# Head sums of all eight channel tiles in one 128x144 tile, spread back by matmul, in the RWKV preparation and gate

**Profiler page.** The page is one execution under the profiler, slowest core; times in us unless marked ns, Lnnn a source line. Parts: engine busy times, 40 slices in busy tenths (PEclk is TensorE's granted clock), DMA queues, the critical chain, the costliest instruction groups (busy, mean ns, idle before and its releaser), DMA issues.

```text
span 4089.3 us, 75760 instructions
## 1 busy us (share of the span) xinstructions
PE 3614.8 (88%) x32656; PEld 3245.4 (79%) x32656; DVE 1651.9 (40%) x2339; ACT 1323.5 (32%) x2108; POOL 376.2 (9%) x826
## 2 busy tenths in 40 slices
PE   5998999899888889999598299968999989989997
PEld 3997999788337679998488188847899969979996
DVE  2335442221451254423433944464544234354422
ACT  2224442223342134422423422212444222244422
POOL 1000000000451100000001033200000000000000
PEclk9998999899796689999699599957999989989997
DMA  4542224445003222244143000001222535412221
GB/s 158 152 146 65 82 81 134 122 124 166 4 1 103 83 59 82 82 124 132 62 125 97 11 16 19 17 26 54 62 82 81 153 90 154 124 57 81 81 79 49
DMA packets 450248, 349.97 MB, mean 86 GB/s; under 512 B 14653, under 2 KB 417101, under 8 KB 449597
## 3 DMA queue, kind: packets, MB, share of 16 engines
q1 hardware_dynamic: 439776, 308.58, 25.8%
q0 software_dynamic: 9616, 35.34, 2.8%
q10 hardware_dynamic: 608, 2.36, 0.2%
HBM read 333.44 MB, written 12.79 MB: 85 GB/s over the span
## 4 chain that ended last, share of the span: by engine, by line
PE 80%; DVE 10%; issue 3%; ACT 3%; POOL 2%; DMA 2%; POOLq 0%; ACTq 0%; DVEq 0%
PE ps L567 55%; PE ps L845 6%; PE ps L791 2%; PE ps L633 2%; PE ps L793 2%; PE ps L792 2%; PE ps L662 1%; PE ps L714 1%; PE ps L752 1%; PE ps L578 1%; DVE XMf L1777 1%; PE ps L590 1%; DVE DR L1825 1%; DVE XMl L1781 1%; PE ps L744 1%
## 5 line engine op out<-in xcount | busy, mean ns | idle before, releaser
L1531 DVE TENSOR_TENSOR SL<-raw,SH 128x1024 fp32r<-128x1024 f32 x408 | 500.3, 1227 | 1612.3 <-ACT SH L1136 1612.3
L1136 ACT ACTIVATE SH<-raw 128x1024 fp32r<-128x1024 f32 x408 | 432.3, 1060 | 1674.3 <-PE ps L567 1279.2
L567 PE MATMUL ps<-Uh,SH 128*128 128x288 f32 x3744 | 808.7, 298 | 2.6 <-DVE GP L1994 2.0
L567 PE MATMUL ps<-Uh,SL 128*128 128x288 f32 x3744 | 801.2, 296 | 0.0
L567 PE MATMUL ps<-Ul,SH 128*128 128x288 f32 x3744 | 801.1, 296 | 0.0
L567 PEld LDWEIGHTS ps<-Uh,SH 128*128 128x128 f32 x3744 | 601.6, 189 | 30.8 <-issue 27.8
L567 PEld LDWEIGHTS ps<-Ul,SH 128*128 128x128 f32 x3744 | 603.0, 189 | 0.0
L567 PEld LDWEIGHTS ps<-Uh,SL 128*128 128x128 f32 x3744 | 603.0, 189 | 0.0
L567 PE MATMUL ps<-Hh,SH 128*128 128x288 f32 x1792 | 394.2, 302 | 6.9 <-DVE SL L1531 4.5
L567 PE MATMUL ps<-Hh,SL 128*128 128x288 f32 x1792 | 384.3, 296 | 0.0
L567 PE MATMUL ps<-Hl,SH 128*128 128x288 f32 x1792 | 383.9, 296 | 0.0
(11 more groups left out here) (397 smaller groups left out, 5023.2 us busy)
## 6 DMA issues: line engine op xcount, KB each, us to landing
raw<-in_ada_w SPq DMA_DIRECT2D x176, 512.0 KB, 4.0
raw<-in_f_w_gu SPq DMA_DIRECT2D x176, 512.0 KB, 3.8
raw<-in_f_w_down SPq DMA_DIRECT2D x64, 448.0 KB, 4.9
raw<-in_a_w_in SPq DMA_DIRECT2D x48, 512.0 KB, 5.3
raw<-in_f_w_down SPq DMA_DIRECT2D x32, 512.0 KB, 5.2
raw<-in_b_w_qkv SPq DMA_DIRECT2D x24, 512.0 KB, 5.2
raw<-in_r_w_rkv SPq DMA_DIRECT2D x24, 512.0 KB, 5.2
PRE<-in_ada_w SPq DMA_DIRECT2D x4, 2048.0 KB, 25.8
```

What stands on the lines that cost most here:

```text
L567: mm = pe.matmul(ps[:, b + h, 0:TH], w, a[:, k, h * TH:(h + 1) * TH], start=on, stop=off)
L1136: copy = lambda out, in_: act.activation(out, in_, ACT.Copy)
L1531: dve.tensor_tensor(SL[:, m.mod(2)], raw[:, n.mod(4)], SH[:, m.mod(2)].bitcast(F32), ALU.subtract)\
```

**Starting point.**

- median of 3 runs: 4081.62 us (4080.53 to 4087.25)
- profiled execution, its own time: 4090.94 us
- its span, first to last instruction: 4089.3 us
- TensorE busy: 88%
- VectorE busy: 40%
- ScalarE busy: 32%
- GpSimd busy: 9%
- mean granted TensorE clock: 0.902 of full speed

**Reference program.**

```python
kk = hd(k * k_k)
kk = kk / jnp.maximum(jnp.sqrt(jnp.sum(kk * kk, axis=-1, keepdims=True)), 1e-12)
k = k * (1 + (a - 1) * k_a)
y, S = _wkv_scan(S0, rh, decay, kh, vh, -kk, kk * ah)
mean = jnp.mean(y, axis=-1, keepdims=True)
var = jnp.mean(jnp.square(y - mean), axis=-1, keepdims=True)
y = ((y - mean) * lax.rsqrt(var + GN_EPS)).reshape(Bn, T, D) * ln_w + ln_b
y = y + (jnp.sum(rh * kh * r_k, axis=-1, keepdims=True) * vh).reshape(Bn, T, D)
out = (y * g) @ w_o
```

**Change tried.** The head sums of all eight tiles are gathered in one bank of PSUM. `head_sums` multiplies a quarter of the tokens (144) of a tile by a window of SEL, a 128x46 tile of zeros with one column of ones for each head, and adds the result into row 32q + 2e + h (quarter q, tile e, head h). So maximum, root and reciprocal run once on RC, 128x144, and no longer eight times on 128x576. `spread_heads` then brings the rows back: for each tile ten matmuls with a broadcast column of the identity write each head's value onto its 64 rows, in two banks of PSUM, from where VectorE reads them as an operand. The bonus sum stays with BO (`bonus`, 512 + 64 columns).

In the preparation ScalarE also computes the factor 1 + (a - 1) * k_a (BY), and GpSimd multiplies BY by IB and R_ by PB and makes the two copies to PC. VectorE keeps four products for each tile and two 128x8 ones. The gate becomes two loops over the tiles with the root between them: the first subtracts the mean and makes the bonus, the second scales, adds and multiplies. The bias ln_b is now added in the last product. The diff, with the removed lines left out (they stand in the listing above):

```diff
@@ -832,15 +837,35 @@
...
+            def head_sums(src, e):
+                for q in range(4):
+                    last = pe.matmul(ps[32 * q:32 * q + 32, HS, 0:TQ], SEL[:, 14 - 2 * e:46 - 2 * e], src[:, q * TQ:(q + 1) * TQ],
+                                     start=(e == 0), stop=(e == KT - 1), skip_group_check=True)
+                return last
+            def spread_heads(e, bank):
+                pick = lambda q, h: ident[:, 32 * q + 2 * e + h:32 * q + 2 * e + h + 1].broadcast_to([P, HD])
+                for q in range(4):
+                    w = min(TQ, NP_TOK - q * TQ)
+                    for h, hh in HEADS:
+                        pe.matmul(ps[hh, bank, q * TQ:q * TQ + w], pick(q, h), RC[:, 0:w], start=True, stop=True,
+                                  skip_group_check=True)
+                for h, hh in HEADS:
+                    last = pe.matmul(ps[hh, bank + 1, 0:T - NP_TOK], pick(3, h), RC[:, w:TQ], start=True, stop=True,
+                                     skip_group_check=True)
+                last.then_inc(st_spread, 1)
+            def bonus(e):
+                pe.wait_ge(bn_in, e + 1)
+                if e:
+                    pe.wait_ge(bn_taken, e)
+                pe.matmul(ps[:, BS, 0:NP_TOK], BO[:], K_[:, e, 0:NP_TOK], start=True, stop=True)
+                pe.matmul(ps[:, BS + 1, 0:NS_TOK], BO[:], K_[:, e, NP_TOK:T], start=True, stop=True).then_inc(bn_out, 1)
...
@@ -1013,11 +1038,17 @@
             def rwkv(s):
...
+                pe.wait_ge(mask_ready, 1)
                 for e in range(KT):
...
+                    pe.wait_ge(st_sq, e + 1)
+                    head_sums(DQ[:, e % 2, :], e).then_inc(st_used, 1)
+                pe.wait_ge(tile_free[0], s.t1 // 2)
+                pe.wait_ge(tile_free[1], s.t1 // 2)
+                pe.wait_ge(st_inv, 1)
+                for e in range(KT):
+                    if e > 1:
+                        pe.wait_ge(st_taken, e - 1)
+                    spread_heads(e, 2 * (e % 2))
...
@@ -1030,18 +1061,36 @@
             def gate(s):
+                for e in range(KT):
+                    last = head_sums(A_[:, e, :], e)
+                last.then_inc(st_sum, 1)
+                pe.wait_ge(st_inv, 2)
+                for e in range(KT + 2):
+                    if e < KT:
+                        if e > 1:
+                            pe.wait_ge(st_taken, KT + e - 1)
+                        spread_heads(e, 2 * (e % 2))
+                        bonus(e)
+                    if e >= 2:
+                        pe.wait_ge(st_sq, KT + e - 1)
+                        last = head_sums(SQ[:, e % 2, :], e - 2)
+                        last.then_inc(st_used, 1)
...
+                pe.wait_ge(st_taken, 2 * KT)
+                pe.wait_ge(bn_taken, KT)
                 for e in range(KT):
...
+                    for j, last in enumerate(low_rank(s.t0 + e, parts)):
...
+                            last.then_inc(main_used, 1)
...
+                            last.then_inc(lr_tile, 1)
+                    if e == 0:
+                        pe.wait_ge(st_inv, 3)
+                    if e > 1:
+                        pe.wait_ge(st_taken, 2 * KT + e - 1)
+                    spread_heads(e, 4 + 2 * (e % 2))
...
@@ -1371,17 +1420,17 @@
...
                 for e in range(KT):
...
+                    if e > 1:
+                        act.wait_ge(st_used, e - 1)
+                    act.activation(DQ[:, e % 2, :], K_[:, e, :], ACT.Square, scale=PT[:, e, R_KK:R_KK + 1]).then_inc(st_sq, 1)
+                act.wait_ge(st_max, 1)
+                act.activation(RC[:], RC[:], ACT.Sqrt).then_inc(st_root, 1)
+                for e in range(KT):
+                    if e > 1:
+                        act.wait_ge(derived, e - 1)
+                        act.wait_ge(rescaled, 2 * (e - 1))
+                    act.activation(BY[:, e % 2, :], B_[:, e, :], ACT.Identity, bias=MKA[:, e:e + 1], scale=PT[:, e, R_KA:R_KA + 1])
                     act.wait_ge(scanned, e + 1)
                     act.activation(PB[:, e % 2, :], A_[:, e, :], ACT.Exp, scale=-DECAY)
                     act.activation(IB[:, e % 2, :], A_[:, e, :], ACT.Exp, scale=DECAY).then_inc(grown, 1)
@@ -1391,10 +1440,13 @@
             def gate(s):
                 for e in range(KT):
...
+                    act.wait_ge(st_taken, KT + e + 1)
+                    if e > 1:
+                        act.wait_ge(st_used, KT + e - 1)
+                    act.activation(SQ[:, e % 2, :], A_[:, e, :], ACT.Square).then_inc(st_sq, 1)
+                act.wait_ge(st_used, 2 * KT)
+                act.activation(RC[:], ps[:, HS, 0:TQ], ACT.Sqrt, bias=GEPS[:], scale=1.0 / HD).then_inc(st_root, 1)
+                for e in range(KT):
...
@@ -1808,34 +1860,29 @@
...
+            def scan(e):
...
             def derive(e):
...
+                A, B, K = A_[:, e, :], B_[:, e, :], K_[:, e, :]
+                kk, by, ib, pb = DK[:, e % 2, :], BY[:, e % 2, :], IB[:, e % 2, :], PB[:, e % 2, :]
+                dve.wait_ge(st_spread, e + 1)
+                dve.scalar_tensor_tensor(kk, K, PT[:, e, R_KK:R_KK + 1], over(2 * (e % 2)), ALU.mult, ALU.mult).then_inc(st_taken, 1)
+                dve.wait_ge(st_taken, e + 1)
...
+                dve.tensor_tensor(B, B, kk, ALU.mult).then_inc(dve_seq, 1)
+                dve.scalar_tensor_tensor(A[:, 1:T], kk[:, 1:T], -1.0, pb[:, 0:T - 1], ALU.mult, ALU.mult).then_inc(dve_seq, 1)
+                count["seq"] += 2
+                dve.wait_ge(dve_seq, count["seq"] - 1)
                 dve.tensor_tensor(B, B, ib, ALU.mult)
...
+                dve.wait_ge(dve_seq, count["seq"])
...
+                dve.tensor_scalar(A[:, NP_TOK:T:NT], kk[:, NP_TOK:T:NT], -1.0, None, ALU.mult)
+                dve.wait_ge(rescaled, 2 * e + 1)
+                dve.tensor_tensor(K, K, by, ALU.mult).then_inc(derived, 1)
             def prompt_unit(w, q, first, b, n):
...
@@ -1913,54 +1960,73 @@
...
+                for e in range(5):
+                    scan(e)
+                dve.wait_ge(st_used, KT)
+                dve.tensor_scalar(RC[:], ps[:, HS, 0:TQ], 1e-24, None, ALU.max).then_inc(st_max, 1)
+                scan(5)
+                dve.wait_ge(st_root, 1)
+                dve.reciprocal(RC[:], RC[:]).then_inc(st_inv, 1)
+                scan(6)
+                scan(7)
                 for e in range(KT):
...
+                dve.wait_ge(rescaled, 2 * KT)
...
             def gate(s):
...
+                par1 = lambda e, r: PT[:, e, r:r + 1]
+                def pair_up(e):
+                    dve.scalar_tensor_tensor(K_[:, e, :], R_[:, e, :], par1(e, R_RK), K_[:, e, :], ALU.mult, ALU.mult)\
+                       .then_inc(bn_in, 1)
...
+                pair_up(0)
+                pair_up(1)
+                dve.wait_ge(st_sum, 1)
+                dve.tensor_scalar(RC[:], ps[:, HS, 0:TQ], 1.0 / HD, None, ALU.mult).then_inc(st_inv, 1)
                 dve.wait_ge(swkv_out, 32 * KT)
                 for e in range(KT):
...
+                    dve.wait_ge(st_spread, KT + e + 1)
+                    dve.tensor_tensor(A_[:, e, :], A_[:, e, :], over(2 * (e % 2)), ALU.subtract).then_inc(st_taken, 1)
+                    if e + 2 < KT:
+                        pair_up(e + 2)
+                    dve.wait_ge(bn_out, e + 1)
+                    dve.tensor_tensor(K_[:, e, :], over(BS), V_[:, e, :], ALU.mult).then_inc(bn_taken, 1)
+                dve.wait_ge(st_root, 2)
+                dve.reciprocal(RC[:], RC[:]).then_inc(st_inv, 1)
+                dve.wait_ge(wkv_out, 16)
+                def normed(e):
+                    dve.wait_ge(st_spread, 2 * KT + e + 1)
+                    dve.scalar_tensor_tensor(A_[:, e, :], A_[:, e, :], par1(e, R_LNW), over(4 + 2 * (e % 2)), ALU.mult, ALU.mult)\
+                       .then_inc(st_taken, 1)
+                def low(e):
+                    dve.wait_ge(hh_ready, s.mix0 + e + 1)
+                    dve.tensor_tensor(XMl[:, e, :], XMf[:, e, :], XMh[:, e, :].bitcast(F32), ALU.subtract).then_inc(mix_ready, 1)
+                dve.wait_ge(bn_taken, KT)
+                for e in range(KT):
+                    normed(e)
+                    if e:
+                        low(e - 1)
+                    dve.wait_ge(st_taken, 2 * KT + e + 1)
+                    link(dve.tensor_tensor(A_[:, e, :], A_[:, e, :], K_[:, e, :], ALU.add))
...
+                    dve.scalar_tensor_tensor(halves_of(XMf[:, e, :]), halves_of(A_[:, e, :]), par1(e, R_LNB), tile_ps(t),
+                                             ALU.add, ALU.mult).then_inc(tile_free[t.mod(2)], 1)
+                low(KT - 1)
...
@@ -2250,6 +2320,13 @@
...
+                for e in range(KT):
+                    by, ib, pb = BY[:, e % 2, :], IB[:, e % 2, :], PB[:, e % 2, :]
+                    pool.wait_ge(grown, e + 1)
+                    pool.tensor_tensor(by, by, ib, ALU.mult).then_inc(rescaled, 1)
+                    pool.tensor_tensor(R_[:, e, :], R_[:, e, :], pb, ALU.mult)
```

(2 more changed lines are left out.)

95 lines of the change are left out of this document (13 added, 82 removed).

**Predicted.** VectorE was taken to bound the preparation, the engine-to-engine chain the gate. Preparation 97.8 to 63.2 us (34.6 less) and gate 118.5 to 64.1 (54.4 less), together 89 less, take the median 4081.6 to 3992 us (3972 to 4022).

**After the run.** Faster: a run takes 2.4% less time than it did.

The changed kernel takes 3985.2 us at the median of four runs (3974.8 to 3995.7), the kernel before 4081.4: a ratio of 0.976 (95% interval 0.974 to 0.978). The medians differ by 96 us; the interval of the ratio stands for 91 to 105. The forecast was 3992 (3972 to 4022). The profiled execution took 3974.8 us.

What follows compares the result with a forecast made beforehand.

Steps and rivals of the forecast that it cites:

- The statistics ahead of the first product: Start of the preparation: squares, head sums, scans, maximum, root, reciprocal and first spread, 13.1 us together.
- The step: Preparation, one tile: VectorE and GpSimd take turns at SBUF products, 3.04 + 2.8 + 0.35 = 6.2 us, eight times.
- No turns taken: Rival, preparation: GpSimd's products hardly disturb VectorE, a tile costs 4.2 us, the preparation 47.3, total 3977; chance 0.10.
- The bound of the preparation would be GpSimd: Rival, preparation: GpSimd sets the pace, slower than before if each product takes 7.5 us; chance 0.02.
- First sums: Start of the gate: eight sums of y 5.1 us, the mean's factor 0.4, two handoffs, 5.7 us in all.
- Loop one: Gate, first loop: TensorE sets 5.0 us a tile at low clock, 2.5 at high; two low, six high, 25 us.
- The halves of a spread lie side by side: Spread matmuls: halves in parallel, 2.2 us at low clock; the rival, one behind the other, gives total 4009, chance 0.12.
- The turn: Gate, between the loops: subtraction, square, sum, root, reciprocal, spread and five handoffs, 4.8 us, first gate tile hidden.
- Loop two: Gate, second loop: VectorE's four operations take 3.2 us a tile with TensorE's 2.7 hidden, eight tiles 25.6 us.
- The end: End of the gate: from the last XMf to `out`, 3.0 us, as before.
- The clock stays low in the gate: Rival, gate: TensorE stays at 1.2 GHz and sets the pace, gate 95.7 us, total 4024; chance 0.13.

Runs made afterwards that it cites:

- p_none: The changed kernel with GpSimd's two products of the preparation left out, its small copies kept: preparation 42.0 us against 59.5, median 3975.3 us.
- p_vector: The changed kernel with all of GpSimd's work in the preparation given to VectorE: preparation 54.0 us against 59.5, median 3985.4 us.
- g_centre: The changed kernel with the gate's mean taken pair by pair by a block sum: gate 53.8 us against 58.7, single run 3995.3 us.
- g_table: The changed kernel with the root's table loaded ahead of the gate's squares: gate 58.3 us against 58.7, single run 3984.3 us.
- g_nobonus: The changed kernel with the gate's bonus matmuls cut from 576 columns to 64: gate 54.7 us against 58.7, single run 3983.4 us.

**Why the prediction was right.**

**Direction, range and place.** Both stages shortened as described, the rest did not move. Forecast 89 less, measured 98.1 by the stages, of which the preparation gave 3.7 and the gate 5.4 more than forecast.

**Preparation: forecast 63.2, measured 59.5.** The statistics ahead of the first product took 11.9 instead of 13.1, about half of it because scans start every 1.27 us where I had taken their duration of 1.36. The step was 6.2 in the forecast and 6.08 in the trace, with the mechanism as told, but the sum was right by two errors against each other. VectorE's own part is 3.68 (p_none), not 4.2: I added durations (0.76) where the pitch is 0.67. And the sum left out kk (0.83), taken to lie beside a GpSimd product; in the trace only GpSimd's copies lie beside it, so it counts in full. Against that, a GpSimd product of 1.40 costs VectorE 1.2, not 1.40, so the two are 2.4 and not 2.8. The last tile was counted at 6.2 too; it took 3.8 to the memset, as GpSimd was done, and the first two took 6.40 and 6.45. "No turns taken" (3977) is refuted by p_vector and p_none: without GpSimd's products the holds are gone. Single runs near its 3977 are scatter, not that case: their stage of 59.5 us has the holds in it.

**What the forecast didn't ask.** It priced GpSimd's products within the change and never against leaving them on VectorE. From its own numbers, 2.8 us of turns against two products of 0.76, the offload was a loss; p_vector measures it, 5.5 us of the stage. "The bound of the preparation would be GpSimd" did not come near: its products took 1.40 alone, as read off from the earlier trace rows, and 1.98 behind VectorE's.

**Gate: forecast 64.1, measured 58.7.** The mis-sized terms, by the list in the forecast:

- First sums 5.7; measured 4.5 to the first spread. Sixty-four records at the low level took 4.07, so 0.51 a tile; the 0.64 was read from a burst of two sets, start and end included.
- Loop one 25; measured 20.9 to the end of the last bonus. This is the step of the forecast that failed in size: the clock did not stay low for two tiles but was at 0.99 from the first spread on. The step at the high level was 2.74, not 2.5 (spread 1.13, bonus 1.23, sums 0.38).
- The halves of a spread lie side by side: sixteen records of 144 columns and four of 64 take 1.13 us together, what one pass of 576 columns takes (1.13 in g_centre). That rival is out.
- The turn 4.8; measured 5.4. The table load, not in the forecast, delays the root by 0.75; taking it out gives 0.44, as the first gate tile is then no longer hidden (g_table).
- Loop two 25.6; measured 24.9, a step of 3.1, VectorE's four operations. The end 3.0, as forecast.

"The clock stays low in the gate" did not happen in any of the twelve profiles with this gate or a variant of it. What g_nobonus adds: it did not fall in the 16 us where TensorE was left a sixth of the time idle.
